# All attends ahead of the projections, the residual turned in two steps, its inverse root moved later

## The edit

TensorE does all four attends first. Then come both halves of the first projection, the first halves of the other three, the second halves of two, the transposes of the first half of the residual, and the last second half. The second half of the residual is turned after the first up panel. In the first up tile the matmuls with `xn1_hi` wait only for the high part, the one with `xn1_lo` for the rest. Two of the four splits of up panels move behind the attends and between the copies. The squares of the residual, their sum, the square root and the inverse root move from the start of the up projection into the down projection (the squares at its panels 12 and 16, the root at 20, the inverse root behind the last split).

```diff
--- before.py
+++ after.py
@@ -154,6 +154,9 @@
 P_RING = 4
 
 SQUARES_AT, SPREAD_AT = 3, 8
+
+
+SQUARES1_AT, ROOT1_AT = (12, 16), 20
 FIRST_SCORES, PAIR_EVERY, TURN_AFTER = N_GROUPS, 5, 3
 
 
@@ -476,10 +479,12 @@
                     mm = pe.matmul(out, w_hi[:, hi_slot(p), w], lo[:, k, cols], start=False, stop=ends)
                 return mm
 
-            def tokens_still(p, out, hi, lo, w, first, last, **more):
+            def tokens_still(p, out, hi, lo, w, first, last, lo_ready=None, **more):
 
                 pe.matmul(out, hi, w_hi[:, hi_slot(p), w], start=first, stop=False, **more)
                 pe.matmul(out, hi, panel_lo(p)[:, w], start=False, stop=False, **more)
+                if lo_ready is not None:
+                    pe.wait_ge(*lo_ready)
                 return pe.matmul(out, lo, w_hi[:, hi_slot(p), w], start=False, stop=last, **more)
 
             halves = slice(0, HALF), slice(HALF, PANEL)
@@ -707,34 +712,35 @@
                                        prob_t[:, n, b * P:(b + 1) * P], start=b == 0, stop=b == BLOCKS - 1)
                 mm.then_inc(pv_done, 1)
 
-            def project(pair):
-
-                p, last = WO0 + pair, pair == PAIRS - 1
-                pe.wait_ge(o_ready, pair + 1)
-                pe.wait_ge(lo_done, p + 1)
-                for part in range(2):
-                    mm = tokens_still(p, score_banks[:, halves[part]], o_hi[:, pair, :], o_lo[:, pair, :], halves[part],
-                                      first=False, last=last, skip_group_check=True)
-                    if last and part == 0:
-                        mm.then_inc(wo_half, 1)
-                mm.then_inc(panel_done, 1)
-
-            attend(0)
-            attend(1)
-            project(0)
-            attend(2)
-            project(1)
-            attend(3)
-            project(2)
-            project(3)
-
+            def project(pair, part):
+
+                p = WO0 + pair
+                if part == 0:
+                    pe.wait_ge(o_ready, pair + 1)
+                    pe.wait_ge(lo_done, p + 1)
+                return tokens_still(p, score_banks[:, halves[part]], o_hi[:, pair, :], o_lo[:, pair, :], halves[part],
+                                    first=False, last=pair == PAIRS - 1, skip_group_check=True)
+
+            def turn_h1(part):
+
+                pe.wait_ge((h1a_ready, h1b_ready)[part], 1)
+                for j in range(part * (KC // 2), (part + 1) * (KC // 2)):
+                    mm = pe.transpose(turn_banks[:, j * P:(j + 1) * P], h1_t[:, j * P:(j + 1) * P], idn[:, :])
+                mm.then_inc(h1_turned, 1)
+
+            for pair in range(PAIRS):
+                attend(pair)
+
+            project(0, 0)
+            project(0, 1).then_inc(panel_done, 1)
+            project(1, 0)
+            project(2, 0)
+            project(3, 0).then_inc(wo_half, 1)
+            project(1, 1).then_inc(panel_done, 1)
+            project(2, 1).then_inc(panel_done, 1)
             pe.wait_ge(t_used, H_G)
-            for j in range(KC):
-                if j % (KC // 2) == 0:
-                    pe.wait_ge(h1a_ready if j == 0 else h1b_ready, 1)
-                mm = pe.transpose(turn_banks[:, j * P:(j + 1) * P], h1_t[:, j * P:(j + 1) * P], idn[:, :])
-                if j % (KC // 2) == KC // 2 - 1:
-                    mm.then_inc(h1_turned, 1)
+            turn_h1(0)
+            project(3, 1).then_inc(panel_done, 1)
 
             def turn_z(n):
 
@@ -758,11 +764,15 @@
                     pe.wait_ge(lo_done, p + 1)
                     for c in range(2):
                         k = 2 * q + c
-                        if n == 0:
-                            pe.wait_ge(xn1_ready, k + 1)
+                        if n == 0 and k < KC // 2:
+                            pe.wait_ge(xn1hi_done, k + 1)
+                        elif n == 0:
+                            pe.wait_ge(xn1hi_act, k - KC // 2 + 1)
                         mm = tokens_still(p, bank(u)[:, :], xn1_hi[:, k, :], xn1_lo[:, k, :], halves[c], first=k == 0,
-                                          last=k == KC - 1)
+                                          last=k == KC - 1, lo_ready=(xn1_ready, k + 1) if n == 0 else None)
                     mm.then_inc(panel_done, 1)
+                    if n == 0 and q == 0:
+                        turn_h1(1)
                 if n:
                     turn_z(n - 1)
             for part in range(2):
@@ -940,22 +950,19 @@
             for pair in range(PAIRS):
                 act.wait_ge(pv_done, pair + 1)
                 act.copy(o_hi[:, pair, :], bank(U_PV + pair)[:, 0:ZONE]).then_inc(ohi_done, 1)
-                hi_part(WO0 + pair + LOOK)
-
-
+                if pair < 2:
+                    hi_part(UP1 + pair)
+
+
+            hi_part(UP1 + 2)
             act.wait_ge(wo_half, 1)
             act.copy(h1_t[:, 0:HALF], score_banks[:, 0:HALF]).then_inc(h1a_ready, 1)
+            hi_part(UP1 + 3)
             act.wait_ge(panel_done, WO0 + PAIRS)
             act.copy(h1_t[:, HALF:], score_banks[:, HALF:]).then_inc(h1b_ready, 1)
             act.wait_ge(h1_turned, 2)
             for j in range(KC // 2, KC):
                 gained(xn1_hi[:, j, :], turn_banks[:, j * P:(j + 1) * P], GMLP1, j).then_inc(xn1hi_act, 1)
-            for part, ready in enumerate((h1a_ready, h1b_ready)):
-                act.wait_ge(ready, 1)
-                cols = slice(part * HALF, (part + 1) * HALF)
-                act.activation(h2_sq[:, cols], h1_t[:, cols], ACT.Square,
-                               accum_out=ss1[:, part:part + 1]).then_inc(ss1_done, 1)
-
             def z1_hi_part(n):
                 act.wait_ge(zt_done, n + 1)
                 c = HALF // P
@@ -973,16 +980,22 @@
                             act.wait_ge(zz_ready, n - 1)
                         act.activation(relu1[:, n % 2, :], bank(u)[:, :], ACT.Relu).then_inc(act_freed, 1)
                     hi_part(p + LOOK)
-                if n == 0:
-                    act.wait_ge(ss1_ready, 1)
-                    act.activation(root1[:, :], ss1[:, 2:3], ACT.Sqrt, scale=1.0 / D,
-                                   bias=cst[:, EPSC:EPSC + 1]).then_inc(std1_done, 1)
-                else:
+                if n:
                     z1_hi_part(n - 1)
             for k in range(FC):
                 hi_part(DOWN1 + k + LOOK)
                 if k == TILE_PANELS - 1:
                     z1_hi_part(UP1_TILES - 1)
+                if k in SQUARES1_AT:
+                    part = SQUARES1_AT.index(k)
+                    cols = slice(part * HALF, (part + 1) * HALF)
+                    act.wait_ge((h1a_ready, h1b_ready)[part], 1)
+                    act.activation(h2_sq[:, cols], h1_t[:, cols], ACT.Square,
+                                   accum_out=ss1[:, part:part + 1]).then_inc(ss1_done, 1)
+                if k == ROOT1_AT:
+                    act.wait_ge(ss1_ready, 1)
+                    act.activation(root1[:, :], ss1[:, 2:3], ACT.Sqrt, scale=1.0 / D,
+                                   bias=cst[:, EPSC:EPSC + 1]).then_inc(std1_done, 1)
 
             for part in range(2):
                 cols = slice(part * HALF, (part + 1) * HALF)
@@ -1245,9 +1258,13 @@
                                   o_hi[:, pair, :].bitcast(F32), ALU.subtract).then_inc(o_ready, 1)
                 dve.wait_ge(o_ready, pair + 1)
                 dve.sem_inc(dve_freed, 1)
-                lo_part(WO0 + pair + LOOK)
+                if pair < 2:
+                    lo_part(UP1 + pair)
+            lo_part(UP1 + 2)
 
             for j in range(KC):
+                if j == KC // 2:
+                    lo_part(UP1 + 3)
                 dve.wait_ge(h1_turned, j // (KC // 2) + 1)
                 turned = turn_banks[:, j * P:(j + 1) * P]
                 if j < KC // 2:
@@ -1258,9 +1275,6 @@
 
                     dve.wait_ge(xn1hi_act, KC // 2)
                 gained_lo(xn1_lo[:, j, :], turned, GMLP1, j, xn1_hi[:, j, :]).then_inc(xn1_ready, 1)
-            dve.wait_ge(ss1_done, 2)
-            dve.tensor_tensor(ss1[:, 2:3], ss1[:, 0:1], ss1[:, 1:2], ALU.add).then_inc(ss1_ready, 1)
-
             def z1_lo_part(n):
                 c = HALF // P
                 dve.wait_ge(z1hi_done, n + 1)
@@ -1280,18 +1294,21 @@
                         dve.tensor_tensor(zz[:, n % 2, :], relu1[:, n % 2, :], relu1[:, n % 2, :],
                                           ALU.mult).then_inc(zz_ready, 1)
                     lo_part(UP1 + n * TILE_PANELS + q + LOOK)
-                if n == 0:
+                if n:
+                    z1_lo_part(n - 1)
+            for k in range(FC):
+                lo_part(DOWN1 + k + LOOK)
+                if k == TILE_PANELS - 1:
+                    z1_lo_part(UP1_TILES - 1)
+                if k == ROOT1_AT:
+                    dve.wait_ge(ss1_done, 2)
+                    dve.tensor_tensor(ss1[:, 2:3], ss1[:, 0:1], ss1[:, 1:2], ALU.add).then_inc(ss1_ready, 1)
+                if k == FC - LOOK:
```

(6 more changed lines are left out.)

## What the kernel has to compute

```python
# layer 1 of two; q, k, v and the dilated attention come before
o = jnp.sum(wts[..., None] * jnp.stack(outs), axis=0)        # heads, after attention
h = h + o.reshape(B, S, H_G * HEAD_DIM) @ w_o[i]             # output projection, residual
hn = rmsnorm(h, norm_mlp[l])                                 # D_MODEL = 1024
h = h + jnp.square(jax.nn.relu(hn @ w_up[l])) @ w_down[l]    # D_FF = 4096
return rmsnorm(h, norm_final)
```

## Baseline

| | us |
|---|---|
| median of 3 runs | 580.46 (579.81 to 580.76) |
| profiled execution, its time | 580.02 |
| its span, slowest core | 578.2 |
| spans of all cores | 575.9 to 578.2 |
| TensorE busy (PE) | 565.1, 98% of the span |
| VectorE busy (DVE) | 404.5, 70% |
| ScalarE busy (ACT) | 294.2, 51% |

### Profiler output for the unedited kernel

One profiled execution on the slowest core, in us unless ns is written; L12 is line 12 of the kernel. 1 busy time (PEld: TensorE's weight loads), 2 busy tenths in 40 slices (PEclk: granted clock), 3 DMA queues, 4 the chain that ended last, 5 costly groups with the idle time before them and its releaser, 6 DMA issues.

```text
span 578.2 us, 8798 instructions; the slowest of 8 cores (575.9 to 578.2 us)
## 1 busy us (share of the span) xinstructions
PE 565.1 (98%) x3432; PEld 526.8 (91%) x3432; DVE 404.5 (70%) x578; ACT 294.2 (51%) x415; POOL 48.4 (8%) x59
## 2 busy tenths in 40 slices
PE   6999999999999999999999999999999999999995
PEld 5899999999999999999999999979998887888884
DVE  3988656667686666666444444588778858999993
ACT  4623323224455555554333333375667658888871
POOL 4300000015200000000011111170000000000001
PEclk7899999999999999999999999999999999999998
DMA  7953333444444444444444444499966547999981
GB/s 212 341 200 134 118 109 114 135 125 154 155 142 153 150 150 147 145 146 154 152 153 156 153 150 145 147 260 332 336 187 186 179 141 219 317 346 332 322 288 36
DMA packets 31289, 108.74 MB, mean 188 GB/s; under 512 B 3600, under 2 KB 5136, under 8 KB 31248
## 3 DMA queue, kind: packets, MB, share of 16 engines
q1 hardware_dynamic: 31248, 108.19, 58.5%
HBM read 107.65 MB, written 0.52 MB: 187 GB/s over the span
## 4 chain that ended last, share of the span: by engine, by line
PE 95%; DVE 2%; DMA 1%; ACT 0%; SPq 0%; issue 0%; DVEq 0%; ACTq 0%
PE bank L472 21%; PE bank L473 21%; PE bank L476 21%; PE bank L481 7%; PE bank L483 7%; PE bank L482 7%; PE bank L652 2%; DMA w_raw<-weights 1%; DVE w_lo L1010 1%; PE bank L654 1%; PE score_banks L614 1%; PE bank L706 1%; PE turn_banks L626 1%; PE score_banks L472 1%; PE score_banks L476 1%; PE bank L674 1%
## 5 line engine op out<-in xcount | busy, mean ns | idle before, releaser
L1010 DVE TENSOR_TENSOR w_lo<-w_raw,w_hi 128x1024 fp32r<-128x1024 f32 x173 | 211.2, 1241 | 30.8 <-ACT w_hi L796 28.3
L796 ACT CAST w_hi<-w_raw 128x1024 fp32r<-128x1024 f32 x173 | 175.8, 1045 | 25.6 <-PE bank L476 19.4
L472 PE MATMUL bank<-xn_hi,w_hi 128*128 128x320 f32 (+1 forms) x432 | 140.4, 325 | 0.0
L473 PE MATMUL bank<-xn_hi,w_lo 128*128 128x320 f32 (+1 forms) x432 | 139.9, 324 | 0.0
L476 PE MATMUL bank<-xn_lo,w_hi 128*128 128x320 f32 (+1 forms) x432 | 139.8, 324 | 0.0
L473 PE MATMUL bank<-z_hi,w_lo 128*128 128x320 f32 x320 | 98.9, 309 | 0.0
L472 PE MATMUL bank<-z_hi,w_hi 128*128 128x320 f32 x320 | 98.9, 309 | 0.0
L476 PE MATMUL bank<-z_lo,w_hi 128*128 128x320 f32 x320 | 98.9, 309 | 0.0
L472 PEld LDWEIGHTS bank<-xn_hi,w_hi 128*128 128x128 f32 x432 | 81.1, 188 | 1.9 <-issue 0.2
L473 PEld LDWEIGHTS bank<-xn_hi,w_lo 128*128 128x128 f32 x432 | 81.1, 188 | 1.9 <-issue 0.2
L476 PEld LDWEIGHTS bank<-xn_lo,w_hi 128*128 128x128 f32 x432 | 81.2, 188 | 1.7
(11 more groups left out here) (203 smaller groups left out, 837.7 us busy)
## 6 DMA issues: line engine op xcount, KB each, us to landing
w_raw<-weights SPq DMA_DIRECT2D x173, 512.0 KB, 4.0
h_raw<-weights SPq DMA_DIRECT2D x15, 512.0 KB, 9.3
xq_raw<-weights SPq DMA_DIRECT2D x10, 512.0 KB, 9.8
h<-x_t SPq DMA_DIRECT2D x8, 224.0 KB, 8.1
w_raw<-weights SPq DMA_DIRECT2D x4, 256.0 KB, 8.6
gfin<-gain_final SPq DMA_DIRECT2D x1, 512.0 KB, 14.7
out_q<-final SPq DMA_DIRECT2D x2, 192.0 KB, 2.2
far_dist<-dist SPq DMA_DIRECT2D x1, 320.0 KB, 6.8
```

The lines of the kernel that those rows point to most:

```text
L472: pe.matmul(out, w_hi[:, hi_slot(p), w], hi[:, k, cols], start=begins, stop=False)
L473: pe.matmul(out, panel_lo(p)[:, w], hi[:, k, cols], start=False, stop=False)
L796: act.copy(w_hi[:, hi_slot(p), :], panel_raw(p)).then_inc(hi_done, 1)
L1010: dve.tensor_tensor(panel_lo(p), panel_raw(p), w_hi[:, hi_slot(p), :].bitcast(F32), ALU.subtract).then_inc(lo_done, 1)
```

## Measured

Run time stayed within half a per cent, down by 0.29%.

| | before | changed |
|---|---|---|
| median, us | 580.29 (7 runs) | 578.50 (7 runs) |
| ratio to before, 95% interval | | 0.9971 (0.9960 to 0.9983) |
| profiled execution, its time | 580.02 | 578.57 |
| span, slowest core | 578.2 | 576.8 |
| first attend to first up matmul, us | 12.67 | 10.55 |

The account below looks back on a forecast made before the run. TensorE was taken to bound the kernel where the change acts. 0.4 + 0.54 - 0.4 gave about 0.5 us, perhaps 0.2 more: 0.7 of 580.46, likeliest 579.7 us, with 578.8 to 580.8 held likely.

Parts of the forecast that it names:

- The wait at the turn of the residual: Between last projection and first up matmul: TensorE idles 0.24 us before the transposes and 0.30 after; both gaps, 0.54, get filled.
- The visits to the attends between projections: Inside the four attends and projections: order changes five times before, once afterwards, about 0.10 us each, so about 0.4 us go.
- The four new changes between matmuls and transposes: At the turn in two steps: four changes to and from the transposes cost about 0.4 us, by the same 0.10.
- The moved work is off the path: Squares and inverse root leave VectorE in the first up tile: perhaps 0.2 us; TensorE waits for neither engine there.
- The feared delay of transfers: Near the end: output panels released up to 3 us later, TensorE waits about 2 us, 582.0; chance of slower 0.10.

## Afterwards

### Why the prediction was wrong

The prediction was 579.7 us, 0.7 below before, called no change with a chance of 0.65. The kernel took 578.5, faster by 0.29%, below the range of 578.8 to 580.8. The mechanism was right: TensorE sets the end there, and what it lost between its matmuls was won. Three terms of the sum were mis-sized, each so that the gain came out too small, and one sentence on the path was wrong for the changed kernel.

- **The wait at the turn of the residual, forecast 0.54 us, was about 1.0.** The forecast took the row of eight transposes, 1.25 us long, as work. Transposes in a row start 0.11 us apart in the changed kernel, so eight are about 0.80, and the row of eight held a wait for the copy of the second half of the residual in its middle. From the last projection matmul's end to the first up matmul there were 1.79 us for 0.80 of work. This was the largest error. With only the second step of the turn undone, both halves being turned together after the last projection, the stretch from the first attend to the last matmul went from 101.94 to 102.50 us.
- **The visits to the attends between projections, forecast 0.4 us, are worth 0.69 by the starts in the two traces.** The forecast had 0.10 us for each change of kind. A visit also makes the twenty attend matmuls themselves slower to get through, 1.24 us instead of 1.13, so it costs about 0.32. With attends first and nothing else the stretch fell by 0.55 us, because the last projection then waited 0.2 us for its input; with two visits put back into the changed kernel it grew by 0.84, of which 0.06 was a wait for VectorE and under 0.1 is not assigned.
- **The four new changes between matmuls and transposes, forecast to cost 0.4 us, cost about 0.17.** Going in shows no cost (0.23 us from the last matmul's start to the first transpose's, as between two matmuls), and coming out the first matmul takes 0.31 and 0.32 us to the next start instead of 0.23. The forecast did not have a short wait for a split of the input in the first up tile, 0.11 us.
- **"The moved work is off the path" nearly holds before and fails after.** This was said of the squares and the inverse root of the residual. By itself, the late root was worth 0.15 us (103.61 to 103.46), near the 0.2 that the forecast allowed for it; so even before, TensorE waited once for a split of a weight panel, where the third up tile begins. Otherwise it did not wait for one in the up projection, because it came late itself; 1.5 us earlier it would have. Putting the squares and the root back into the changed kernel cost 1.10 us (101.94 to 103.04) and left a time of 579.42 us, no longer different from the kernel before. In the kernel before, the split of the fifth up panel ends 1.25 us ahead of that panel's first matmul, in the changed kernel only 0.55 us ahead (483.57 against 484.12), and the squares put back delay it by 1.05. The forecast counted the move as a small extra and did not see that 1.1 us of the gain depend on it.
- **The feared delay of transfers did not come.** The forecast's way to slower was that the output panels are released later and TensorE then waits about 2 us for weights. The casts of the changed kernel still wait for TensorE, 0.3 us at most in 11 waits, and for no transfer.

The main cause of the 1.67 us (103.61 to 101.94 from the first attend to the last matmul) is that TensorE loses less between its matmuls on the way to the first up matmul, which it reaches 2.12 us sooner (10.55 against 12.67 us after the first attend). In the first up tile 0.62 us of this go back, 0.36 for the four transposes that were moved there and 0.26 for small losses; that leaves 1.50, and another 0.15 is won where the third up tile begins. TensorE keeps this only because the squares and the root are no longer in the way of the splits. With them in the way, all the rest of the change kept 0.57 us (103.61 to 103.04).

The parts don't add up: taken out of the changed kernel one by one, attends first cost 0.84, the second step of the turn 0.56 and the late root 1.10, 2.50 us in sum for a gain of 1.67. The late root makes most of the difference: it is worth 0.15 us while TensorE comes late and 1.10 once it comes early. Not tried alone were the finer wait of the first up tile (high part and rest waited for apart), the order of the half projections and the two moved splits of up panels, so their shares stay open.

### What to carry to other kernels

Measure a gap on TensorE from start to start across the whole change of work, and size the work inside it from a place where it runs without a wait; a row that merges several instructions hides the waits between them. Ask of every engine that "isn't waited for" by how much it is early: that margin, and not the absence of a wait, is what a faster neighbour can use up. Work that is needed only at the end is cheap to leave in a stretch with spare time and expensive in one where its engine is full, even if the old trace shows hardly a wait for it.

### What the runs showed of the hardware

Four fp32 transposes of 128x128 in a row start 0.11 us apart (476.82, 476.93, 477.04 and 477.15 in the changed kernel). From the first one's start to the next matmul's start it is 0.36 us, and that matmul takes 0.31 to the next start instead of 0.23, so the four cost about 0.44 us in all, while their row is 0.60 long. A visit of twenty 128x128 attend matmuls between 128x512 projection matmuls costs about 0.32 us beside its 1.13 us of work: 0.10 going in, 0.11 inside, 0.11 coming out. The stretch from the first attend to the last matmul repeats to within 0.11 us over the eight cores of a run, while the times of the kernel before spread over 1.4 us (579.52 to 580.92). In an up tile's step of 5.92 us TensorE and VectorE were both busy for all of it, at a granted clock of 1.00 (changed kernel, 489.57 to 495.49).
